# Weights of an MLP loaded by half units in place of whole units

**Profile.** The page is one execution under the profiler, slowest core; times in us unless marked ns, Lnnn a source line. Parts: engine busy times, 40 slices in busy tenths (PEclk is TensorE's granted clock), DMA queues, the critical chain, the costliest instruction groups (busy, mean ns, idle before and its releaser), DMA issues.

```text
span 164.9 us, 2187 instructions; the slowest of 8 cores (162.4 to 164.9 us)
## 1 busy us (share of the span) xinstructions
PE 153.2 (93%) x838; PEld 85.9 (52%) x838; DVE 69.2 (42%) x138; ACT 69.0 (42%) x111; POOL 30.0 (18%) x54
## 2 busy tenths in 40 slices
PE   7979989999999999999999999999999999987860
PEld 7757868774885356866747233333333333313640
DVE  0448996999349995889912420000000000000031
ACT  0749984237985989879262010130011002101021
POOL 1345944000103997000001110000000000000000
PEclk9999999999999999999999999999999999999996
DMA  5899999999999999999999999999999999999912
GB/s 154 222 321 323 324 342 340 336 342 328 316 310 296 342 338 330 332 344 326 338 344 336 323 320 342 322 318 336 340 332 360 348 340 324 346 346 297 338 52 64
DMA packets 8750, 51.24 MB, mean 311 GB/s; under 512 B 1122, under 2 KB 1186, under 8 KB 3364
## 3 DMA queue, kind: packets, MB, share of 16 engines
q1 hardware_dynamic: 8516, 50.95, 93.7%
q10 hardware_dynamic: 224, 0.16, 0.3%
HBM read 50.84 MB, written 0.26 MB: 310 GB/s over the span
## 4 chain that ended last, share of the span: by engine, by line
issue 40%; PE 40%; DVE 7%; DMA 6%; ACT 3%; SPq 1%; POOLq 0%; POOL 0%; ACTq 0%
PE ps L408 9%; PE ps L420 7%; PE ps L423 6%; PE ps L426 6%; DMA raw<-lru_blocks_dram 6%; DVE u_lo L981 3%; DVE split L968 2%; PE ps L523 2%; DVE x_sq_sum L974 2%; PE ps L474 1%; PE ps L477 1%; PE ps L480 1%; PE ps L561 1%; PE ps L550 1%; PE ps L571 1%
## 5 line engine op out<-in xcount | busy, mean ns | idle before, releaser
L409 PE MATMUL ps<-raw,u 128*64 128x512 f32 x64 | 28.6, 594 | 0.0
L408 PE MATMUL ps<-raw,u 128*64 128x512 f32 x64 | 28.6, 594 | 0.0
L1208 DVE TENSOR_TENSOR y_out<-ps,final_gain 128x384 f32<-128x384 f32 x1 | 0.6, 558 | 61.8 <-ACT squares L928 61.8
L408 PE MATMUL ps<-raw,f 128*64 128x512 f32 x48 | 21.5, 594 | 1.1 <-DMA raw<-w_stream_dram 1.1
L409 PE MATMUL ps<-raw,f 128*64 128x512 f32 x48 | 21.5, 594 | 0.0
L340 POOL TENSOR_TENSOR rstd<-mean_sq,minus_half 128x1 f32<-128x1 f32 x4 | 2.2, 550 | 89.3 <-DVE mean_sq L1215 63.8
L408 PEld LDWEIGHTS ps<-raw,u 128*64 128x64 f32 x64 | 8.5, 137 | 17.1 <-issue 16.5
L420 PE MATMUL ps<-split,u_hi 128*128 128x512 f32 x48 | 14.5, 410 | 0.0
L408 PEld LDWEIGHTS ps<-raw,f 128*64 128x64 f32 x48 | 6.4, 137 | 14.8 <-issue 12.2
L917 ACT ACTIVATE f<-ps 128x512 f32<-128x512 f32 x4 | 2.4, 597 | 27.0 <-PE ps L629 27.0
L423 PE MATMUL ps<-split,u_hi 128*128 128x512 f32 x48 | 13.6, 391 | 0.0
(11 more groups left out here) (162 smaller groups left out, 271.6 us busy)
## 6 DMA issues: line engine op xcount, KB each, us to landing
raw<-w_stream_dram SPq DMA_DIRECT2D x42, 1024.0 KB, 9.5
xt<-x_cols_dram SPq DMA_DIRECT2D x3, 512.0 KB, 10.7
raw<-lru_blocks_dram SPq DMA_DIRECT2D x3, 512.0 KB, 11.6
raw<-w_stream_dram SPq DMA_DIRECT2D x3, 512.0 KB, 7.7
xt<-x_cols_dram SPq DMA_DIRECT2D x2, 256.0 KB, 3.6
raw<-lru_blocks_dram SPq DMA_DIRECT2D x2, 256.0 KB, 5.1
raw<-w_stream_dram SPq DMA_DIRECT2D x2, 256.0 KB, 8.0
consts<-consts_dram SPq DMA_DIRECT2D x1, 368.0 KB, 13.0
```

Source lines behind the costliest of these rows:

```text
L408: pe.matmul(dst[0:OWN, :], act, weights[:, first_col:first_col + COLS], start=first, stop=last)
L409: return pe.matmul(dst[OWN:P, :], act, weights[:, first_col + COLS:first_col + 2 * COLS], start=first, stop=last)
```

**Old kernel.**

- time, median of 3 runs: 165.38 us (165.06 to 166.04)
- the profiled execution, its own time: 166.71 us
- its span, slowest core (core 5): 164.9 us
- spans of all cores: 162.4 to 164.9 us
- TensorE matmul, busy: 153.2 us (93%)
- VectorE, busy: 69.2 us (42%)
- ScalarE, busy: 69.0 us (42%)
- main DMA queue, share of 16 engines' span: 93.7%, 8516 packets, 50.95 MB
- HBM read: 50.84 MB
- 1 MB weight loads: 42, median 9.5 us from issue to landing
- 512 KB weight loads: 3, median 7.7 us

**Reference program.**

```python
def reference(x, norm1_g, w_in, ..., w_out, norm2_g, w_mlp_up, w_mlp_down, final_g):
    u = rms_norm(h, norm1_g[l])
    z = u @ w_in[l]                                  # 1024 x 2560
    ...                                              # attention and the recurrent branch
    h = h + mixed @ w_out[l]                         # 1024 x 1024
    u = rms_norm(h, norm2_g[l])
    f = jnp.square(jax.nn.relu(u @ w_mlp_up[l]))     # 1024 x 4096
    h = h + f @ w_mlp_down[l]                        # 4096 x 1024
    return rms_norm(h, final_g)                      # all in float32
```

**Modification.** Each of the 32 MLP units now comes in two transfers of 128 partitions x 1024 float32 (512 KB, 4 KB a partition), each contiguous in HBM; the second signals a semaphore of its own for the slot. Unit 45 keeps its half and two quarters. The first half of unit n waits for the first half of unit n - 3, the second half for the second half of it. TensorE waits for each half before it reads it. The matmuls and their order are the same.

```diff
+def late_uses(n):
+    return sum(raw_slot(m) == raw_slot(n) for m in range(UNIT_MLP, n))
...
-        late_half_in = sem("late_half_in")
+        late_half_in = [sem(f"late_half_in{s}") for s in range(RAW_SLOTS)]
...
+        def wait_late_half(eng, n):
+            eng.wait_ge(late_half_in[raw_slot(n)], 16 * (late_uses(n) + 1))
...
-                if n < UNITS - 2:
-                    load(n)
+                keep_in_flight(n)
+                load_piece(n, 0, 2, raw_in[slot])
+                if n - IN_FLIGHT >= UNIT_MLP:
+                    wait_late_half(sp, n - IN_FLIGHT)
+                if n < UNITS - 1:
+                    load_piece(n, 2, 4, late_half_in[slot])
                 else:
-                    keep_in_flight(n)
-                    if n == UNITS - 2:
-                        load_piece(n, 0, 2, raw_in[slot])
-                        load_piece(n, 2, 4, late_half_in)
-                    else:
-                        load_piece(n, 0, 2, raw_in[slot])
-                        load_piece(n, 2, 3, last_quarter_in[0])
-                        load_piece(n, 3, 4, last_quarter_in[1])
+                    load_piece(n, 2, 3, last_quarter_in[0])
+                    load_piece(n, 3, 4, last_quarter_in[1])
...
                     if k == 0:
                         wait_raw(pe, n)
+                    else:
+                        wait_late_half(pe, n)
...
-    for k, ends in ((-2, (0, 2, 4)), (-1, (0, 2, 3, 4))):
+    for k in range(UNIT_MLP - UNIT_K, UNITS - UNIT_K):
+        ends = (0, 2, 4) if k < UNITS - UNIT_K - 1 else (0, 2, 3, 4)
         pieces = [units[k][:, a * COLS:b * COLS].reshape(-1) for a, b in zip(ends, ends[1:])]
         units[k] = np.concatenate(pieces).reshape(P, UNIT)
```

More of the change, by code:

```diff
@@ L676, in last_down @@
                     for k in range(CB):
+                        if k == CB // 2:
+                            wait_late_half(pe, n)
                         ins = block((n - LAST_GROUP) * CB + k, n, k * COLS, slice(0, COLS // 2), bank(EARLY_OUT), False)
@@ L681, in last_down @@
                     if q == CB:
-                        pe.wait_ge(late_half_in, 16)
+                        wait_late_half(pe, LAST_GROUP + 2)
                     ins = block(q, LAST_GROUP + 2, 2 * q * LATE_COLS, slice(COLS // 2, EARLY_COLS), bank(EARLY_OUT), q == 2 * CB - 1)
```

**After the run.** The edit cost 1.4% of the run time.

The changed kernel takes 168.5 us against 165.39 us (medians of 7 executions each). The ratio is 1.0138, 95% interval 1.0100 to 1.0175: slower by 1.4%, or 2.3 us. The profiled execution took 167.12 us with a span of 165.3 us.

The account below looks back on a forecast made before the run. The prediction took the DMA stream of weights to bound the kernel. The only term counted was about +0.9 us for 4 KB rows and twice the completions, giving 166.3 us, range 164.3 to 168.9.

Parts of the forecast that it names:

- the transfers set the pace and the end is the end of the stream: MLP stage, 60 to 144 us: 16 DMA engines 1.00 busy at 334 GB/s; the kernel ends with the stream plus an unchanged epilogue.
- TensorE's earlier start on first halves takes nothing off the path: MLP units: no gain from starting early, since the last two units are already split and only the last landing counts.
- the 30 added issues fit into SyncE's idle time: SyncE's queue: 30 more transfer issues cost nothing, as it spends 89.3 us in 33 waits for earlier landings.
- the limit by halves changes nothing: DMA queue: as deep as before or half a unit deeper, but engines busy all the time have nothing to fill.
- the rows of 4 KB cost rate: 31.5 MB of MLP weights: 94.3 us at 334 GB/s, 99.1 at 318; of the 4.8 us more, about +0.9 counted.
- a fifth: Share of the 4.8 us row cost counted, about +0.9 us, because the 4 KB stretches were short and mixed with other loads.
- twice the completions: MLP stream: named beside the 4 KB rows as what is left to change the rate, with no size of its own.
- The way to the other side: MLP stream: completions by halves raise the rate to 338, 1.1 us less, 150 us dip 0.2 less: 164.1 us; faster 0.19.

**Why the prediction was right in direction and too small in size.**

The main cause of the measured outcome: the MLP weights arrive in rows of 4 KB instead of 8 KB, so in twice as many packets, and each added packet costs its DMA engine about 9 ns (median 309 ns for 8 KB, 159 for 4 KB). The DMA engines set the pace of the MLP stage, and they delivered 331.4 GB/s in place of 337.6. By the packets that is 2.2 us for 3840 added ones, by the rates of the two profiled executions 1.7 us. The measured loss is 2.3 us, of which the 480 added completion packets, at 9 ns each, would make up 0.3.

It is shown from both sides. With rows of 4 KB in one transfer of 1 MB per unit, and waits by whole units again, the kernel took 168.83 us, a ratio of 1.0148 against 1.0138 for the whole change. With rows of 8 KB and the two transfers, two completions and limit by halves of the change kept, the rate was 339.5 GB/s and the ratio 1.0092; the mean span was then 0.6 us above the kernel before, against 2.2 to 2.3 us with 4 KB rows. And rows of 2 KB, again in one transfer, gave 310.1 GB/s and a ratio of 1.0534.

Step by step:

- That the transfers set the pace and the end is the end of the stream: right in the main. The DMA share is 1.00 in the MLP stage of both kernels, and over the eight cores the last unit's matmuls begin at 156.1 us before and 157.5 after, as much later as the mean spans grew. But two of the eight cores of before, 0 and 7, did not wait for the last units at all, because TensorE had come late to them. And the prediction took the last matmuls, at 157.54 us in before, to begin when the last quarter had landed: that line of the trace holds the 32 matmuls of the whole last unit, which its first half released.
- That TensorE's earlier start on first halves takes nothing off the path: right. It reached the last four units 0.2 us earlier on average and then waited for weights on every core.
- That the 30 added issues fit into SyncE's idle time: right. It still waited 81.5 us for landings ahead of the MLP units.
- That the limit by halves changes nothing: right. With the limit by whole units put back, the ratio was 1.0162, inside the interval of the changed kernel.
- That the rows of 4 KB cost rate: right, but the term was mis-sized, 0.9 us where the packets' times give 2.2. The prediction took short stretches of before for ones with 4 KB rows, at 321 and 315 GB/s near the start and 281 near the end. It set the first two against 334, worked out 4.8 us and counted a fifth. Of the three stretches only the first (8 to 12 us) moved almost only rows of 4 KB: from 16 to 20 us most packets were of 2.9 and 8 KB, and from 150 to 152 us a quarter were of 8 KB. Other stretches of before with almost only 4 KB rows (length in us, granted TensorE clock, DMA share, GB/s) differ widely among themselves:

```profile
12.00:14.00 2.00, 1.00 1.04 299
14.00:16.00 2.00, 1.00 1.00 346
...
152.00:154.00 2.00, 1.00 0.93 332
```

- Such stretches could not size the term, and the fifth was not worked out from anything: their scatter was a reason for doubt, not for a factor of five. The single packets of the same trace could: in before too, the median packet took 309 ns with 8 KB and 159 ns with 4 KB, which gives the 2.2 us.
- The same step held "twice the completions" beside the rows as a cost, without a size. By their packets they cost 0.3 us. With 4 KB rows, taking them away gained nothing that could be told from the scatter. With 8 KB rows, about 0.3 us of the 0.6 us in the mean span stays unexplained; the order of the partitions in that run may have a part.
- The way to the other side, a rate of 338 GB/s by a smoother queue, in place of 334: it did not happen, and no run showed a gain in time from halves. The 334 was the rate of the slowest core alone; the eight cores of before averaged 337.6 already.

The direction so came from the right mechanism. The size, 0.9 us of 2.3, came from a guess, and the range was wide enough to hold the outcome.

The Trainium skill, in "DMA: Bandwidth & Descriptors", section "Why small descriptors are slow (HBM only)", gives a fixed overhead of about 3 cycles a packet beside one cycle for each 32 bytes. As an estimate by that page, 8 KB rows carry 1.2% of overhead, 4 KB rows 2.3% and 2 KB rows 4.7%, so 1.2% and 3.5% apart from the first. The direction agrees with these runs, the size doesn't: the rates measured fell by 1.8% and 8.1%, and the measurement decides. In these traces 32 bytes took 1.17 ns (150 ns for the 4096 bytes between a packet of 4 KB and one of 8 KB), so the 9 ns beside them are 7 to 8 such cycles and not 3.

**What to carry to other kernels.**

Where the DMA engines were busy all the time, as here, cutting the transfers ahead of the last ones finer bought nothing, and it was paid for in the length of the rows. Such a cut can be priced from the trace of the kernel before: the added packets, times the extra time of one (two short packets less one long one), divided by 16 engines. Cut so that each partition's row stays long: two transfers with rows of 8 KB kept the full rate, though the time came back only to a ratio of 1.0092. If a row must be cut, lay each piece out contiguously in HBM, as the same 4 KB rows at a pitch of 8 KB cost 7% here instead of 1.4%.

**What the runs showed of the hardware.**

- The rate still depends on the row well above 2 KB: on eight busy cores 310.1 GB/s with 2 KB, 329.5 to 331.4 with 4 KB, 337.6 to 339.5 with 8 KB, all at a DMA share of 0.98 to 1.01. The share did not tell these rates apart.
- A packet had a fixed cost of about 9 ns beside its bytes: the median packet took 9 ns with 4 bytes, 84 with 2 KB, 159 with 4 KB and 309 with 8 KB. The means lie higher, at 104, 197 and 386 ns for the last three.
- Rows of 4 KB at a pitch of 8 KB gave 291 to 324 GB/s, mean 307, with the cores of one execution far apart; the same rows laid out contiguously gave 330 to 333. The median packet took 159 ns in both, so the loss lies in a minority of slow packets; the mechanism was not tested.
- A completion shows as 16 packets under 512 B for each transfer. At 9 ns each, 480 of them take 0.3 us of 16 engines, and the time did not show them where the rows were 4 KB (1.0148 without, 1.0138 with).
